# First turns behind six norms in two parts of 256 tokens, and the residual's scale and shift by row blocks at the end of VectorE's turns

### What is the reference?

```python
...
        x = x + (1.0 + gt1) * y
        h = modulate(rms_norm(x, norm_mlp_g[i]), sh2, sc2)
        x = x + (1.0 + gt2) * sq_relu_mlp(h, mlp_up[i], mlp_down[i])
    return rms_norm(x, final_g)
```

### What was edited?

At the six norms (in front of `f0_up0`, `d_qk`, `f1_up0`, `g0_up0`, `x_k` and `g1_up0`) the last turn of the linear ahead, the transposes and the first turn behind are rewritten for two halves of 256 tokens. Token blocks 0 and 1 are normalised, transposed, modulated and split first, and the first turn's matmuls run on them; the transposes of blocks 2 and 3 are put behind slices 4 and 6 of that first half's second weight tile, and then the turn runs on the second half. In the five feature-major linears this makes each first-turn matmul 256 columns wide; in `x_k` the halves are pairs of token blocks and the width stays. Bank groups are shifted by one turn in front of these linears. VectorE turns the first half between the statistics of blocks 1 and 2. `dve_ln_rows` moves from the start to the end of a turn. Behind `m_out` and `f0_dn1`, the matmuls of the last modulation block run ahead of the last token block. Loads of gates and gains move with the norm's turn. The rest of the diff renames the callers in the same way.

```diff
+HALF = S // 2
+HALVED = ("f0_up0", "d_qk", "f1_up0", "r_r", "g0_up0", "x_k", "g1_up0")
 
...
         for x in lin:
+            turn += x.name in HALVED
             x.first, x.turn0 = at, turn
...
 
     def row(self, name):
...
+    def pe_first_f(self, pe, L, u, ends, late):
+        for h in range(2):
+            c = slice(HALF * h, HALF * h + HALF)
+            for s in range(2):
+                w = L.tile(0, s)
+                pe.wait_ge(self.V, "split", w)
+                for kt in range(KT):
+                    for n in range(2):
+                        b = 2 * s + n
+                        bank, o = L.group(0) + b, kt * 256 + n * P
+                        if kt == h == 0 and bank in self.free:
+                            pe.wait_ge(*self.free[bank])
+                        pe.wait_ge(self.V, "u", u, h, kt)
+                        m = self.product(pe, self.bank[bank][:, c], [x[:, w % SLOTS, o:o + P] for x in (self.whigh, self.wlow)],
+                                         [x[:, kt, c] for x in self.u], kt == 0, kt == KT - 1)
+                        if h and kt == KT - 1:
+                            m.then_inc(*self.T.up("sum", L.name, 0, b))
+                            self.free[bank] = (ends(b), "got", L.name, 0, b)
+                    if h == 0 and s == 1:
+                        late(kt)
+                if h:
+                    self.T.mark("used", w)
+        if L.ada:
+            self.pe_ada(pe, L.ada[0])
+
+    def pe_first_t(self, pe, L, u, ends, late):
+        for h in range(2):
+            for q, (k0, nk) in enumerate(L.pieces):
+                w = L.tile(0, q)
+                pe.wait_ge(self.V, "split", w)
+                for j in range(nk):
+                    for t in (2 * h, 2 * h + 1):
+                        bank = L.group(0) + t
+                        if q == j == 0 and bank in self.free:
+                            pe.wait_ge(*self.free[bank])
+                        pe.wait_ge(self.V, "u", u, h, k0 + j)
+                        m = self.product(pe, self.bank[bank][:], [y[:, k0 + j, t * P:(t + 1) * P] for y in self.u],
+                                         [y[:, w % SLOTS, j * 512:(j + 1) * 512] for y in (self.whigh, self.wlow)],
+                                         q == 0 and j == 0, q == 1 and j == nk - 1)
+                        if q == 1 and j == nk - 1:
+                            m.then_inc(*self.T.up("sum", L.name, 0, t))
+                            self.free[bank] = (ends, "got", L.name, 0, t)
+                    if h == 0 and q == 1:
+                        late(k0 + j)
+                if h:
+                    if q == 0:
+                        m.then_inc(*self.T.up())
+                    self.T.mark("used", w)
...
                     bank = L.group(i) + t
+                    if ada_early and i == L.turns - 1 and i < len(L.ada) and final and t == TT - 1 and j == 0:
...
                 self.T.mark("used", w)
-            if i < len(L.ada):
...
+    def half_place(self, st, h, f):
+        bank, o = (self.turn_group[st] + f // 2) % 8, f % 2 * HALF
+        return bank, o, self.stage[:, f // 2 % 2, o:o + HALF], slice(HALF * h, HALF * h + HALF)
+
+    def pe_turn_rows(self, pe, st, src, ready, t):
+        pe.wait_ge(*ready(t))
+        for f in range(KT):
+            b, o, _, _ = self.half_place(st, 0, f)
+            if t >= 2:
+                pe.wait_ge(self.A, "full", st, 0, f | 1)
+            elif b in self.free:
+                pe.wait_ge(*self.free[b])
+            m = pe.transpose(self.bank[b][:, o + t % 2 * P:o + t % 2 * P + P], src(t)[:, f * P:(f + 1) * P], self.ident)
+            if t % 2:
+                m.then_inc(*self.T.up("turned", st, t // 2, f))
+        if t == TT - 1:
+            for f in range(1, KT, 2):
+                self.free[self.half_place(st, 1, f)[0]] = (self.A, "full", st, 1, f)
+
+    def pe_turn_late_rows(self, pe, st, src, ready):
+        def late(kt):
+            if kt == 4:
+                self.pe_turn_rows(pe, st, src, ready, 2)
+            if kt == 6:
+                self.pe_turn_rows(pe, st, src, ready, 3)
+        return late
+
+    def act_turn_half(self, a, st, scale, bias, h):
+        for f in range(KT):
+            b, o, full, c = self.half_place(st, h, f)
+            a.wait_ge(self.T, "turned", st, h, f | 1)
+            if h or f >= 4:
+                a.wait_ge(self.V, "u", st, h if f >= 4 else 0, (f - 4) % KT)
+            a.activation(full, self.bank[b][:, o:o + HALF], ACT.Identity, scale=scale[:, f:f + 1], bias=bias[:, f:f + 1]).then_inc(
+                *self.A.up("full", st, h, f))
+            if f % 2:
+                a.wait_ge(self.A)
+                a.activation(self.u[0][:, f, c], full, ACT.Copy).then_inc(*self.A.up("high", st, h, f))
+
+    def dve_turn_half(self, v, st, h):
+        for f in range(KT):
+            _, _, full, c = self.half_place(st, h, f)
+            hi, lo = self.u[0][:, f, c], self.u[1][:, f, c]
+            if f % 2:
+                v.wait_ge(self.A, "high", st, h, f)
+            else:
+                v.wait_ge(self.A, "full", st, h, f)
+                v.tensor_copy(hi, full).then_inc(*self.V.up())
+                v.wait_ge(self.V)
+            v.tensor_tensor(lo, full, hi.bitcast(F32), ALU.subtract).then_inc(*self.V.up("u", st, h, f))
+
+    def act_norm_turn(self, a, name, st, scale, bias, begun, unit, before=None, loads=None):
+        L = self.lin[name]
+        i = L.turns - 1
+        self.act_ahead_all(a, name, i)
+        begun(0)
+        self.act_ahead(a, name, i, len(L.pieces) - 1)
+        unit(0)
+        begun(1)
+        unit(1)
+        if before:
+            before()
+        self.act_turn_half(a, st, scale, bias, 0)
+        for t in (2, 3):
+            begun(t)
+            unit(t)
+        if loads:
+            loads()
+        self.act_turn_half(a, st, scale, bias, 1)
+
+    def dve_norm_turn(self, v, name, st, gates, alpha, tmp, stats, close):
+        L = self.lin[name]
+        i = L.turns - 1
+        cols = slice(i * 512, (i + 1) * 512)
+        place = lambda t: self.stage[:, t, :] if t < 2 else tmp[:, t - 2, :]
+
+        def scaled(t):
+            v.wait_ge(self.T, "sum", name, i, t)
+            v.wait_ge(self.V)
+            v.tensor_tensor(place(t), self.sums(name, i, t)[:], gates[:, cols], ALU.mult).then_inc(*self.V.up("got", name, i, t))
+
+        def added(t):
+            xs = self.X[:, t, cols]
+            v.wait_ge(self.V)
+            if alpha == 1.0:
+                v.tensor_tensor(xs, xs, place(t), ALU.add).then_inc(*self.V.up("x", name, i, t))
+            else:
+                v.scalar_tensor_tensor(xs, xs, alpha, place(t), ALU.mult, ALU.add).then_inc(*self.V.up("x", name, i, t))
+            stats(t, xs)
+
+        self.dve_ahead_all(v, name, i)
+        scaled(0)
+        added(0)
+        scaled(1)
+        close(0)
+        added(1)
+        scaled(2)
+        close(1)
+        self.dve_ahead(v, name, i, len(L.pieces) - 1)
+        if i < len(L.ada):
+            self.dve_ada_take(v, L.ada[i])
+        scaled(3)
+        self.dve_turn_half(v, st, 0)
+        added(2)
+        added(3)
+        close(2)
+        close(3)
+        self.dve_turn_half(v, st, 1)
+
     def act_norm_rows(self, a, tiles, n):
         a.dma_start(tiles[0][:], self.row("ln_g")[n * D:(n + 1) * D].partition_broadcast(P)).then_inc(*self.ln_in[n].landed())
         a.dma_start(tiles[1][:], self.row("ln_b")[n * D:(n + 1) * D].partition_broadcast(P)).then_inc(*self.ln_in[n].landed("rows"))
 
-    def dve_residual(self, v, name, st, gates, alpha, lnst=None, follow=None):
...
-    def dve_ln_behind(self, v, st, lnst, t):
+    def dve_ln_stats(self, v, st, lnst, t, xs):
+        v.wait_ge(self.V)
+        v.bn_stats(lnst[:, t, 6:12], xs).then_inc(*self.V.up())
         self.dve_ln_var(v, st, lnst, t)
-        for e in self.behind(t):
-            self.dve_ln_shift(v, st, lnst, e)
+
+    def dve_ln_turn(self, v, name, before, st, gates, alpha, tmp, lnst):
+        self.dve_residual(v, name, before, gates, alpha, lnst, turns=1)
+        self.dve_norm_turn(v, name, st, gates, alpha, tmp, lambda t, xs: self.dve_ln_stats(v, before, lnst, t, xs),
+                           lambda t: self.dve_ln_shift(v, before, lnst, t))
+
+    def act_ln_turn(self, a, name, before, st, lnst, loads=None):
+        self.act_residual(a, name, turns=1)
+        self.act_norm_turn(a, name, st, self.fold[:, 0:8], self.fold[:, 8:16], lambda t: self.act_ln_dev(a, before, lnst, t),
+                           lambda t: self.act_ln_unit(a, before, lnst, t), loads=loads)
 
...
+    def dve_rms_turn(self, v, name, before, st, gates, tmp):
+        self.dve_residual(v, name, before, gates, 1.0, turns=1)
+        self.dve_norm_turn(v, name, st, gates, 1.0, tmp, lambda t, xs: None if t else self.dve_rms_eps(v, name),
+                           lambda t: self.dve_rms(v, st.split()[0], t))
+
```

(121 more changed lines are left out.)

12 lines of the change are left out of this document (4 added, 8 removed).

### What does the profiler show before the change?

The page is one execution under the profiler, slowest core; times in us unless marked ns, Lnnn a source line. Parts: engine busy times, 40 slices in busy tenths (PEclk is TensorE's granted clock), DMA queues, the critical chain, the costliest instruction groups (busy, mean ns, idle before and its releaser), DMA issues.

```text
span 3166.5 us, 45854 instructions
## 1 busy us (share of the span) xinstructions
PE 2985.3 (94%) x19638; PEld 2434.7 (77%) x19656; DVE 1981.5 (63%) x3051; ACT 1090.8 (34%) x1667; POOL 97.7 (3%) x116
## 2 busy tenths in 40 slices
PE   6998999999988999997999999899999998899999
PEld 5876888887865788884867887678887877778887
DVE  5856897787567896787455777654444255554353
ACT  2334432233156332233333333242223244542122
POOL 0000000000000000000002222000000001000000
PEclk8999999999998999998999999899999999999999
DMA  8751554545530464542210000222322220032232
GB/s 235 187 160 54 180 179 163 183 160 173 189 106 21 153 199 146 200 163 65 95 49 11 13 13 10 103 87 97 103 93 92 83 94 27 8 107 93 94 105 81
DMA packets 236543, 346.08 MB, mean 109 GB/s; under 512 B 19620, under 2 KB 121964, under 8 KB 236340
## 3 DMA queue, kind: packets, MB, share of 16 engines
q1 hardware_dynamic: 221236, 329.63, 32.3%
q10 hardware_dynamic: 15104, 13.52, 1.3%
HBM read 340.97 MB, written 2.15 MB: 108 GB/s over the span
## 4 chain that ended last, share of the span: by engine, by line
PE 80%; DVE 11%; ACT 5%; DMA 2%; issue 1%; SPq 0%; DVEq 0%; ACTq 0%
PE bank L141 79%; DVE w_tiles L150 2%; PE bank L144 2%; DVE w_low L150 1%; DMA first_ada<-in_w_ada 1%; ACT w_high L147 1%; DVE ada_acc L162 1%; DMA weight_ring<-in_d_w_in 1%; DVE w_g L150 1%; ACT w_tiles L147 1%; DVE x_natural L162 1%; ACT L147 1%; ACT stage L147 0%; DVE d_sm L168 0%; DVE x_sm L168 0%
## 5 line engine op out<-in xcount | busy, mean ns | idle before, releaser
L150 DVE TENSOR_TENSOR w_low<-weight_ring,w_high 128x2048 fp32r<-128x2048 f32 (+2 forms) x212 | 463.8, 2188 | 450.4 <-ACT w_high L147 450.4
L147 ACT ACTIVATE w_high<-weight_ring 128x2048 fp32r<-128x2048 f32 (+2 forms) x212 | 388.1, 1831 | 610.4 <-DMA weight_ring<-in_mlp_down 178.9
L141 PE MATMUL bank<-u_high,w_high 128*128 128x512 f32 x1472 | 578.4, 393 | 12.1 <-DVE w_low L150 6.2
L141 PE MATMUL bank<-u_high,w_low 128*128 128x512 f32 x1472 | 574.8, 390 | 0.0
L141 PE MATMUL bank<-u_low,w_high 128*128 128x512 f32 x1472 | 574.6, 390 | 0.0
L141 PE MATMUL bank<-w_high,u_high 128*128 128x512 f32 x896 | 353.3, 394 | 6.8 <-DVE w_low L150 2.5
L141 PE MATMUL bank<-w_low,u_high 128*128 128x512 f32 x896 | 351.1, 392 | 0.0
L141 PE MATMUL bank<-w_high,u_low 128*128 128x512 f32 x896 | 351.0, 392 | 0.0
L141 PEld LDWEIGHTS bank<-u_high,w_high 128*128 128x128 f32 x1472 | 277.5, 189 | 70.6 <-ACT stage L147 7.1
L141 PEld LDWEIGHTS bank<-u_high,w_low 128*128 128x128 f32 x1472 | 277.4, 188 | 58.7
L141 PEld LDWEIGHTS bank<-u_low,w_high 128*128 128x128 f32 x1472 | 277.7, 189 | 57.0
(11 more groups left out here) (411 smaller groups left out, 4362.5 us busy)
## 6 DMA issues: line engine op xcount, KB each, us to landing
ada_ring<-in_mod_w SPq DMA_DIRECT2D x48, 1024.0 KB, 7.5
weight_ring<-in_f_w_up SPq DMA_DIRECT2D x44, 1024.0 KB, 5.1
ada_ring<-in_w_ada SPq DMA_DIRECT2D x40, 1024.0 KB, 7.1
weight_ring<-in_mlp_up SPq DMA_DIRECT2D x32, 1024.0 KB, 5.4
weight_ring<-in_mlp_down SPq DMA_DIRECT2D x32, 1024.0 KB, 5.0
weight_ring<-in_f_w_down SPq DMA_DIRECT2D x24, 768.0 KB, 4.7
weight_ring<-in_m_w_in SPq DMA_DIRECT2D x16, 1024.0 KB, 10.2
weight_ring<-in_d_w_in SPq DMA_DIRECT2D x12, 1024.0 KB, 5.3
```

The source lines that it names most:

```text
L141: return self.e.matmul(out, l, r, start=start, stop=stop, skip_group_check=True)
L147: return self.e.activation(out, in_, f, **kw) if self.live else QUIET
L150: return self.e.tensor_tensor(out, a, b, op) if self.live else QUIET
```

### How fast was the old version?

| | |
|---|---|
| median of 3 runs | 3165.83 us (3165.27 to 3168.71) |
| profiled execution, span | 3166.5 us |
| PE busy | 2985.3 us (94%) |
| PEld busy | 2434.7 us (77%) |
| DVE busy | 1981.5 us (63%) |
| ACT busy | 1090.8 us (34%) |
| chain that ended last | PE 80%, DVE 11%, ACT 5%, DMA 2% |

### What was expected?

TensorE was taken to bound the kernel. 8.1 us saved (x_k 3.3, g0 and g1 1.5 each, d_qk 1.3, earlier modulation sums 0.5) less 4 lost (f0, f1) gave 4 net: 3162 us, range 3150 to 3172.

### What happened to the run time?

About level: a run takes 0.21% more time than it did.

The changed kernel takes 3172.95 us (median of 20 runs, 3165.07 to 3182.45) against 3166.15 us for the kernel before (20 runs): a ratio of 1.0021, 95% interval 1.0012 to 1.0029. It is slower, by 6.8 us. The profiled execution of the changed kernel took 3169.37 us, with a span of 3168.1 us.

The account below looks back on a forecast made before the run.

Parts of the forecast that it names:

- The waits at the norm go: At six norms, TensorE's waits for normalised rows and first turned slice (7.4, 4.3, 7.3 us) shrink; products start some 6 us earlier.
- 4 us a boundary: At each of six norms, the gain before costs from earlier first products and 16 of 32 transposes moved behind them.
- the 20 us of waits: TensorE's estimated waits over the six boundaries, x_gate's and short ones included, 3.5 us of it around the first.
- `f0_up0` and `f1_up0` lose 2 us each, because VectorE's second half ends late: There VectorE is 20.91 of 22.00 us busy; sums, convolution and split come late for the second turn, 2 us slower each.
- `g0_up0` and `g1_up0` gain 1.5 us each: At the norms feeding g0 and g1, the forecast put the gain at 1.5 us each.
- 2.3 and 0.5 to 1: Costs: 2.3 us for narrow matmuls in each feature-major first turn, 0.5 to 1 us for insertion waits for rows 2 and 3.
- Narrow matmuls cost 0.12 us each: In five feature-major first turns, 96 matmuls of 512 columns become 192 of 256, at 0.12 us each, adding 2.3 us.
- `x_k` gains 3.3 us, `d_qk` 1.3: At the norms before x_k, which keeps its matmul width, and d_qk: forecast gains of 3.3 and 1.3 us.
- Moving scale and shift takes little out: Around f0 and f1, moving them back takes only one pair of 1.23 us operations out of VectorE's busy stretch.

### Why was the prediction wrong?

Forecast were 3162 us, 4 us less than before; measured were 3172.95, 6.8 us more.

The main cause of the slowdown is VectorE in `f0_up0` and `f1_up0`. There it forms modulation sums, convolutions and splits and is busy 113 of 123 us between the norm and the last turn. The change lets TensorE start its first products 6.3 and 5.0 us sooner behind the first transpose, but VectorE reaches its modulation sum later: in `f0_up0` 21.2 us behind the first transpose, where before it was 19.3 us with 2.5 us of scale and shift in it. Without these the delay is 4.4 us. 2.5 us of it are idle time, waiting for the second half's statistics and slices; 1.9 us are the halves themselves (a low part of 256 columns takes 0.43 us, one of 512 takes 0.69).

So VectorE's split of the second turn's weights comes late. TensorE starts that turn 1.0 and 2.3 us later than before, counted from the first transpose, and the turn itself takes 2.5 and 1.6 us longer, for its granted clock is at half for 6.8 and 3.4 us around the end of the wait. Later turns make up for 0.2 and 0.4 us of this, and the last one starts 3.3 and 3.5 us later, 6.8 us in the two. That this is just what the medians differ by is chance: other stretches gain and lose too. With 4.7 us of VectorE's sums left out in each of the two linears, the changed kernel took 3160.78 us, 12 us less; with the same sums left out, the kernel before did not get faster (3169.16 us, ratio 1.0002).

Point by point:

- *The waits at the norm go.* Right for the normalised rows: TensorE's waits for `x_natural` and `g_xn` fell from 11.7 to 1.6 us. Wrong for the first turned slice: of the 7.3 us that the forecast counted, 6.7 stay, now as waits for VectorE's low part. So the first products start 4.0 to 6.3 us sooner behind the first transpose, where 6 were forecast at each. The forecast's 4 us a boundary also make 24 us over six, more than the 20 us of waits that it set out from.
- *`f0_up0` and `f1_up0` lose 2 us each, because VectorE's second half ends late.* Right in mechanism, too small in size: 3.3 and 3.5 us. One thing that was missing is the clock behind the wait of some 4 us: the second turn of `f0_up0` took 24.2 us at a granted clock of 0.89, against 21.7 at 1.00. The other is that VectorE has no time to catch up. With convolution and split put ahead of the modulation sum, the second turn started 4.4 us sooner, and the third at 58.2 us behind the first transpose, where it was 58.0. The fall of the clock agrees with the Trainium skill, "TensorE: Matmul & The Clock Gate", Part 1, which says that an idle TensorE goes back to half its clock.
- *`g0_up0` and `g1_up0` gain 1.5 us each.* This step failed most: they lose 1.4 and 2.0 us, 6.4 of the 9.6 us between the 4 us forecast as gained and the 5.6 us lost at the six norms in the traces. By the forecast's own terms, 4 us less 2.3 and 0.5 to 1, the gain would have been 0.7 to 1.2. The sum had the waits ahead of the first product and the narrow matmuls, but put the wait behind the first turn at nothing. Both first turns hold their weight tiles until the second half is done. In `g0_up0` the first product starts 4.3 us sooner behind the first transpose and the second turn only 0.4. Its split came 0.5 us late, and a later weight tile, whose place in the ring came free only in the second half, landed late:

```profile
2104.78 0.50 PE L143 MATMUL bank<-u_high,w_high 128*128 128x512 f32 x1 [0.48 <-DVE w_low L152]
2117.30 0.50 PE L143 MATMUL bank<-u_high,w_high 128*128 128x512 f32 x1 [1.35 <-DVE w_low L152]
...
2098.58 14.40 DMA weight_ring<-in_mlp_up
```

  The last line is the chain's: 14.4 us from issue to landing. Before the change the same tile was issued 4.2 us sooner and took 9.8 us. This was read from the trace and not tried. In the traces of five variants with the same code here the tile took 12.8 to 14.0 us and the wait of 1.35 us was 0 to 0.9, so 1.4 us is the upper end of what `g0_up0` loses. In `g1_up0` VectorE waited 3.0 us for the final gain, whose load the change pushes behind the second half; issued sooner, the wait of TensorE fell from 2.4 to 0.5 us and the kernel took 3168.47 us.
- *Narrow matmuls cost 0.12 us each.* Right: 78 of them took 9.3 us from the first start to the last, 0.121 us each, so that 192 take 23.2 us and 96 wide ones 21.7. That is 1.5 us a turn where TensorE sets the pace, a little less than the 2.3 forecast. In `f0_up0` and `f1_up0` it costs nothing: with 64 of them left out in each, the kernel took 3172.61 us. The Trainium skill, "TensorE: Matmul & The Clock Gate", section "Wait — 56ns, not 53.3ns?", gives columns over 2.4 GHz and about 2.5 ns more from start to start of back-to-back matmuls, 109 ns for 256 columns as an estimate; with a weight load ahead of each the trace shows 121.
- *`x_k` gains 3.3 us, `d_qk` 1.3.* They gained 1.9 and 2.7. In `x_k` TensorE waits 0.7 us for block 2. In `d_qk` the clock helped: before, TensorE ran at half its clock over the norm and into the first turn, after, the transposes ran at the full one. That is in part chance: in the trace of the kernel before with part of a modulation sum left out in `f0_up0` and `f1_up0`, whose code in `d_qk` is the same, the half clock lasted 6.8 us and not 13.7, and the stretch was 2.2 us shorter.

Before the change, in that second trace of it, then after it:

```profile
753.20:766.90 13.70, 11.49 (x39) 9.35 (x40) 10.13 (x20) 10.54 (x15) 0.00 (x0) 0.50 0.10 30
```

```profile
754.00:760.80 6.80, 5.45 (x23) 4.64 (x24) 5.04 (x10) 3.98 (x6) 0.00 (x0) 0.50 0.16 51
```

```profile
748.00:760.00 12.00, 9.25 (x66) 8.05 (x66) 10.99 (x26) 10.07 (x17) 0.00 (x0) 1.00 0.58 202
```

- *Moving scale and shift takes little out.* Too low: with them alone put back to the start of the turn, the kernel took 3180.3 us (5 runs), 7.4 us more, about one pair of operations of 2.5 us in each of `f0_up0`, `f1_up0` and `d_qk`. Without the move the halves would have cost about 14 us.

### What carries over to other kernels?

When a wait of the bound engine is taken away by cutting its input into smaller pieces, add up the time of the engine that cuts, up to the next point where the bound engine needs something else from it, here the next turn's weights. Here that engine was busy nine tenths of the stretch already (113 of 123 us): the gain at the front was given back at the next wait, another order of the same work did not bring it in, and less work did. Look too at what else moves with the code: a small load that slid behind the second half cost 1.9 us.

### What did the runs show of the hardware?

Executions of one kernel differ with the granted clock: of the changed kernel's 20, one of 3165.07 us had a mean clock of 0.978 and one of 3182.45 us 0.972. They spread over 17 us, the 20 of the kernel before over 10; but 35 of the kernel before in another series spread over 19, so the spread is not the change's. The profiled execution of the changed kernel lies in the lower half, so its trace shows less than the median lost. How much of the 6.8 us is clock lost in other executions stays open.

A split into halves costs VectorE more than the halves of the time: 0.43 us for 256 columns, 0.69 for 512, so each cut adds about 0.17 us. For ScalarE's modulation it is 0.51 us (two in 1.02) against 0.73 (two in 1.45).
